# Pool products among the heads, gate products at their end, with a GpSimd copy of the own tokens

**Trace summary.** One profiled execution on the slowest core, in us unless ns is written; L12 is line 12 of the kernel. 1 busy time (PEld: TensorE's weight loads), 2 busy tenths in 40 slices (PEclk: granted clock), 3 DMA queues, 4 the chain that ended last, 5 costly groups with the idle time before them and its releaser, 6 DMA issues.

```text
span 419.3 us, 6231 instructions; the slowest of 8 cores (416.7 to 419.3 us)
## 1 busy us (share of the span) xinstructions
PE 401.5 (96%) x2416; PEld 352.0 (84%) x2416; DVE 301.4 (72%) x417; ACT 255.9 (61%) x369; POOL 3.0 (1%) x11
## 2 busy tenths in 40 slices
PE   2999999999999999999999999999999999999994
PEld 1888888978989898988989989999998878888883
DVE  2568898898777545434555367699997889967983
ACT  3575772784737333332335184699766899787762
POOL 1000001000000000000000000000000000000000
PEclk9999999999999999999999999999999999999998
DMA  6999756691817112201404761499999999999951
GB/s 182 315 335 338 265 142 211 211 295 62 217 46 192 71 52 63 62 0 52 111 2 123 233 207 52 136 298 325 338 335 316 318 344 336 343 286 288 343 208 51
DMA packets 25869, 84.96 MB, mean 203 GB/s; under 512 B 3408, under 2 KB 5072, under 8 KB 25840
## 3 DMA queue, kind: packets, MB, share of 16 engines
q1 hardware_dynamic: 25568, 84.45, 63.4%
q0 software_dynamic: 128, 0.10, 0.1%
q10 hardware_dynamic: 144, 0.01, 0.0%
HBM read 83.98 MB, written 0.57 MB: 202 GB/s over the span
## 4 chain that ended last, share of the span: by engine, by line
PE 80%; DVE 11%; ACT 4%; issue 2%; DMA 1%; ACTq 0%; DVEq 0%
PE lin_ps L1184 21%; PE lin_ps L1173 11%; PE s_ps L1290 9%; PE lin_ps L1210 8%; PE s_ps L1114 5%; PE lin_ps L1267 5%; DVE w_lo L850 4%; PE s_ps L1267 4%; PE s_ps L1231 3%; PE lin_ps L1114 3%; PE tp_ps L1254 2%; PE s_ps L1080 1%; PE tp_ps L1114 1%; PE s_ps L1282 1%; PE tp_ps L1124 1%
## 5 line engine op out<-in xcount | busy, mean ns | idle before, releaser
L850 DVE TENSOR_TENSOR w_lo<-w_raw,w_hi 128x1024 fp32r<-128x1024 f32 (+1 forms) x74 | 87.8, 1213 | 27.0 <-ACT w_hi L703 26.6
L703 ACT ACTIVATE w_hi<-w_raw 128x1024 fp32r<-128x1024 f32 (+1 forms) x74 | 75.3, 1049 | 14.1 <-PE lin_ps L1184 6.7
L1184 PE MATMUL lin_ps<-h_lo,w_hi 128*128 128x512 f32 x128 | 50.8, 397 | 0.0
L1184 PE MATMUL lin_ps<-h_hi,w_lo 128*128 128x512 f32 x128 | 49.9, 390 | 0.0
L1184 PE MATMUL lin_ps<-h_hi,w_hi 128*128 128x512 f32 x128 | 49.9, 390 | 0.0
L1173 PE MATMUL lin_ps<-w_lo,h_hi 128*128 128x256 f32 x128 | 37.0, 289 | 0.0
L1173 PE MATMUL lin_ps<-w_hi,h_hi 128*128 128x256 f32 x128 | 36.2, 283 | 0.0
L1173 PE MATMUL lin_ps<-w_hi,h_lo 128*128 128x256 f32 x128 | 36.2, 283 | 0.0
L765 ACT ACTIVATE k_hi<-k_raw 128x512 fp32r<-128x512 f32 x16 | 10.1, 631 | 35.2 <-DVE k_raw L945 35.2
L1184 PEld LDWEIGHTS lin_ps<-h_lo,w_hi 128*128 128x128 f32 x128 | 24.0, 188 | 6.5 <-issue 1.4
L1184 PEld LDWEIGHTS lin_ps<-h_hi,w_lo 128*128 128x128 f32 x128 | 24.0, 188 | 5.1
(11 more groups left out here) (331 smaller groups left out, 1021.5 us busy)
## 6 DMA issues: line engine op xcount, KB each, us to landing
w_raw<-in_weights SPq DMA_DIRECT2D x78, 512.0 KB, 6.7
w_raw_val<-in_weights SPq DMA_DIRECT2D x16, 512.0 KB, 17.6
w_raw_map<-in_weights SPq DMA_DIRECT2D x13, 512.0 KB, 18.5
w_raw_own<-in_weights SPq DMA_DIRECT2D x9, 512.0 KB, 19.5
x_tok<-in_x SPq DMA_DIRECT2D x8, 512.0 KB, 18.9
x_raw<-in_x_t SPq DMA_DIRECT2D x7, 512.0 KB, 13.3
w_raw_end<-in_weights SPq DMA_DIRECT2D x6, 512.0 KB, 19.2
scale_bc<-in_weights SPq DMA_DIRECT2D x3, 512.0 KB, 18.6
```

The source lines that it names most:

```text
L703: act.activation(unit(u, 0)[:, c], raw_unit(u)[:, c], ACT.Copy).then_inc(w_hi_ready, 1)
L850: dve.tensor_tensor(unit(u, 1)[:, c], raw_unit(u)[:, c], f32(unit(u, 0))[:, c], ALU.subtract).then_inc(w_lo_ready, 1)
L1184: ins = pe.matmul(lin_bank(item), unit(units[0], w)[:, cols(k, P)], h_t[x][:, k, cols(half, HALF)], start=(k, w, x) == (0, 0, 1), stop=(k, ...
```

**Old kernel.**

- time, median of 3 runs: 424.73 us (422.0 to 443.5)
- the profiled execution's own time: 421.12 us
- its span: 419.3 us (cores 416.7 to 419.3)
- TensorE (PE) busy: 401.5 us, 96%
- VectorE (DVE) busy: 301.4 us, 72%
- ScalarE (ACT) busy: 255.9 us, 61%
- GpSimd (POOL) busy: 3.0 us, 1%
- bytes moved: 84.96 MB
- chain that ended last: PE 80%, DVE 11%, ACT 4%

**Task.**

```python
h = rms_norm(x, ln_mix_g[l])
proj = h @ w_in[l]
q, k, v, u, gate_logits = jnp.split(proj, splits, axis=-1)
o = diff_attention(q, k, v, rel_bias_table, lam)      # 8 heads, softmax maps A1 - lam * A2
o = rms_norm(o, subln_g[l], SUBLN_EPS) * (1.0 - lambda_init)
y_attn = o.reshape(B, S, ATTN_WIDTH) @ w_proj_attn[l]
y_pool = multiscale_pool(u, w_pool_grp[l], pool_scale[l]) @ w_proj_pool[l]
g_attn, g_pool = jnp.split(jax.nn.sigmoid(gate_logits), N_BRANCHES, axis=-1)
x = x + (g_attn * y_attn + g_pool * y_pool) @ w_out[l]
h = rms_norm(x, ln_mlp_g[l])
x = x + jnp.square(jax.nn.relu(h @ w_mlp_up[l])) @ w_mlp_down[l]
return rms_norm(x, ln_final_g)
```

**Modification.** The `lin.pp` products move from the end of the heads into them, the `lin.ga` products to their end. After the last `lin.pp` product, GpSimd copies the own tokens' columns of h (high and low part, 128x1024 each) into map_t, and `lin.ga` reads them there. TensorE waits for the copy ahead of the last product of keys and values. The rooms over h are free after keys, values, `lin.q` and `lin.gp`; those over map_t after `lin.ga`. The lists ATTENTION and MERGE are reordered.

The end of ATTENTION, from the scores of head 7, and the start of MERGE:

```diff
-    S.7 sq.6 lin.ga.1 e.S.7 w exp.7.1 e.lin.ga.1 w exp.7.0 diff.7 w lin.ga.2 e.lin.ga.2 lin.ga.3 w PT.7 w
-    tp.o.0 e.lin.ga.3 e.PT.7 w lin.pp.0 l.PT.7 w w e.tp.o.0 w l.tp.o.0 gates.ga e.lin.pp.0 w w AV.7 lin.pp.1 e.lin.pp.1 e.AV.7 w
-    o_norm.4.7 sq.7
+    S.7 w e.S.7 exp.7.1 lin.ga.0 e.AV.6 e.lin.ga.0 w
+    exp.7.0 sq.6 diff.7 lin.ga.1 w lin.ga.2 w w e.lin.ga.1 PT.7 tp.o.0 e.PT.7 w l.PT.7 e.lin.ga.2 w lin.ga.3 e.tp.o.0 l.tp.o.0
+    e.lin.ga.3 AV.7 gates.ga e.AV.7 o_norm.4.7 sq.7
 MERGE
-    o_norm.7.8 lin.pp.2 w lin.pp.3 e.lin.pp.2 tp.o.1 w e.lin.pp.3 pre.lin.pa.0 e.tp.o.1 w l.tp.o.1 w pre.lin.pa.1 lin.pa.0 lin.pa.1 w
-    pre.lin.pa.2 w e.lin.pa.0 w w pre.lin.pa.3 lin.pa.2 e.lin.pa.1 w tp.m.0 lin.pa.3 pre.lin.out.0 w e.tp.m.0 l.tp.m.0 e.lin.pa.2
-    tp.m.1 pre.lin.out.1 e.lin.pa.3 w w pre.lin.out.2 e.tp.m.1 lin.out.0 l.tp.m.1 w w w lin.out.1 tp.h2.0 e.lin.out.0 e.lin.out.1 w w
-    e.tp.h2.0 l.tp.h2.0 lin.out.2 w lin.out.3 w e.lin.out.2 e.lin.out.3 w w
+    o_norm.7.8 tp.o.1 pre.lin.pa.0 w w w e.tp.o.1 w pre.lin.pa.1 l.tp.o.1 lin.pa.0 w lin.pa.1 pre.lin.pa.2 w pre.lin.pa.3 w w
+    e.lin.pa.0 e.lin.pa.1 w tp.m.0 lin.pa.2 w lin.pa.3 w pre.lin.out.0 e.tp.m.0 l.tp.m.0 e.lin.pa.2 e.lin.pa.3 tp.m.1 pre.lin.out.1 w w
+    pre.lin.out.2 e.tp.m.1 l.tp.m.1 w w lin.out.0 lin.out.1 tp.h2.0 w e.lin.out.0 e.lin.out.1 w w e.tp.h2.0 l.tp.h2.0 lin.out.2 w
+    lin.out.3 e.lin.out.2 e.lin.out.3 w w w
```

In the rest of ATTENTION the products `lin.gp.2` and `lin.gp.3` come earlier (in heads 2 and 3) and `lin.pp.0` to `lin.pp.3` stand in heads 4 to 6; between `lin.pp.3` and the last value product V.3.7 lie K.7.1, PT.6 and V.3.4 to V.3.6. The code:

```diff
@@ -282,8 +282,8 @@
                 DONE[u] = ("lin_full", LIN[item] + 1)
     keys = [("K", HEADS - 1, half) for half in range(2)]
     values = [("V", HEADS // 2 - 1, t) for t in range(TB)]
-    own = [("lin", w, g) for w in ("q", "gp", "ga") for g in range(NG)]
-    pools = [("lin", "pp", g) for g in range(NG)]
+    own = [("lin", w, g) for w in ("q", "gp") for g in range(NG)]
+    pools = [("lin", "ga", g) for g in range(NG)]
     scores = [("S", HEADS - 1)]
 
     RAW.extend(slots([(RAW_SLOTS, None), (END_RAW, keys + values + own), (MAP_RAW, pools),
@@ -512,6 +512,7 @@
         o_inv = sem("o_inv")
         o_normed = sem("o_normed")
         gate_on = sem("gate_on")
+        own_copied = sem("own_copied")
         m_ready = sem("m_ready")
         mid_squared = sem("mid_squared")
         mid_ssq = sem("mid_ssq")
@@ -572,8 +573,8 @@
 
         def turned(w, part, k):
 
-            return {"map": z_t, "pp": map_t, "pa": o_t, "out": m_t, "up": h2_t}[w][:, part, k] \
-                if w in ("map", "pp", "pa", "out", "up") else h_t[part][:, k, 0:P]
+            return {"map": z_t, "pp": map_t, "ga": map_t, "pa": o_t, "out": m_t, "up": h2_t}[w][:, part, k] \
+                if w in ("map", "pp", "ga", "pa", "out", "up") else h_t[part][:, k, 0:P]
 
         def round_to(item, part):
 
@@ -651,7 +652,7 @@
                 if u in NEAR_AHEAD:
                     load_near(NEAR_AHEAD.index(u))
                 if u == OWN_AHEAD:
-                    sp.wait_ge(lin_full, 1 + max(LIN[i] for i in LIN if i[0] in ("K", "V") or i[1] in ("ga", "pp")))
+                    sp.wait_ge(lin_full, 1 + max(LIN[i] for i in LIN if i[0] in ("K", "V") or i[1] in ("q", "gp")))
                     sp.dma_start(x_own[:, :], x_blocks[0]).then_inc(own_in, 16)
                 if u == FINAL_AHEAD:
                     sp.wait_ge(lin_full, LIN[("up", NF - 3)] + 1)
@@ -692,6 +693,9 @@
             pool.wait_ge(bias_stored, 32)
             for i in range(2):
                 pool.memset(bias[0:CHUNK, i * S + CHUNK:i * S + P], NEG).then_inc(masks_set, 1)
+            pool.wait_ge(lin_full, 1 + max(LIN[("lin", "pp", g)] for g in range(NG)))
+            for part in range(2):
+                pool.tensor_copy(map_t[:, part], f32(h_t[part][:, :, 0:P])).then_inc(own_copied, 1)
 
         @block.scalar
         def _(act):
@@ -1090,6 +1094,8 @@
             def wait_unit(u):
                 pe.wait_ge(w_lo_ready, u + 1)
 
+            last_of_h = max((i for i in LIN if i[0] in ("K", "V")), key=LIN.get)
+
             for item in PLAN:
 
                 if item[0] in ("e", "l"):
@@ -1099,6 +1105,8 @@
                 item = item[1:] if ahead else item
                 kind = item[1] if item[0] == "lin" else item[0]
                 units = units_for(item)
+                if item == last_of_h:
+                    pe.wait_ge(own_copied, 2)
                 if kind == "VX":
 
                     k = item[1]
```

More of the change, by code:

```diff
@@ L104 @@
 ATTENTION = """
[L105 to L116, removed]
@@ L117 @@
-    tp.o.0 e.lin.ga.3 e.PT.7 w lin.pp.0 l.PT.7 w w e.tp.o.0 w l.tp.o.0 gates.ga e.lin.pp.0 w w AV.7 lin.pp.1 e.lin.pp.1 e.AV.7 w
-    o_norm.4.7 sq.7
+    S.0 e.lin.map.3 e.S.0 e.tp.map.0 exp.0.1 exp.0.0 K.1.0 l.tp.map.0 e.K.1.0 tp.map.1 l.K.1.0 diff.0 K.1.1 e.tp.map.1 e.K.1.1 w
+    lin.q.2 PT.0 e.PT.0 l.PT.0 l.K.1.1 e.lin.q.2 l.tp.map.1 w w lin.q.3 e.lin.q.3 AV.0 e.AV.0 sq.0 tp.q.1 e.tp.q.1 S.1 e.S.1 exp.1.1 w
+    K.2.0 K.2.1 exp.1.0 e.K.2.0 l.K.2.0 diff.1 PT.1 e.PT.1 e.K.2.1 l.K.2.1 w w l.PT.1 lin.gp.0 w w lin.gp.1 e.lin.gp.0 w e.lin.gp.1
@@ new lines @@
+    AV.1 S.2 l.tp.q.1 e.AV.1 e.S.2 exp.2.1 K.3.0 e.K.3.0 K.3.1 exp.2.0 l.K.3.0 diff.2 e.K.3.1 PT.2 e.PT.2 l.K.3.1 l.PT.2 w sq.1 V.2.0
+    e.V.2.0 w l.V.2.0 V.2.1 e.V.2.1 AV.2 e.AV.2 V.2.2 l.V.2.1 w e.V.2.2 lin.gp.2 l.V.2.2 e.lin.gp.2 w sq.2 S.3 w K.4.0 e.S.3 exp.3.1
+    exp.3.0 e.K.4.0 diff.3 K.4.1 PT.3 e.K.4.1 e.PT.3 l.K.4.0 l.K.4.1 V.2.3 lin.gp.3 l.PT.3 e.V.2.3 l.V.2.3 e.lin.gp.3 V.2.4 w e.V.2.4 w
+    V.2.5 AV.3 e.AV.3 l.V.2.4 S.4 gates.gp e.V.2.5 l.V.2.5 K.5.0 e.S.4 w exp.4.1 exp.4.0 e.K.5.0 diff.4 l.K.5.0 K.5.1 w e.K.5.1 V.2.6
@@ new lines @@
+    PT.4 sq.3 e.PT.4 l.K.5.1 e.V.2.6 l.V.2.6 V.2.7 e.V.2.7 l.V.2.7 w lin.pp.0 w e.lin.pp.0 w V.3.0 w e.V.3.0 l.V.3.0 V.3.1 l.PT.4 S.5
+    e.S.5 e.V.3.1 AV.4 e.AV.4 l.V.3.1 exp.5.1 K.6.0 e.K.6.0 K.6.1 exp.5.0 diff.5 PT.5 e.PT.5 e.K.6.1 l.PT.5 w l.K.6.0 lin.pp.1 w
+    lin.pp.2 e.lin.pp.1 l.K.6.1 w V.3.2 w sq.4 AV.5 e.lin.pp.2 V.3.3 e.V.3.2 l.V.3.2 S.6 e.S.6 e.V.3.3 exp.6.1 K.7.0 l.V.3.3 w e.K.7.0
+    e.AV.5 w w sq.5 exp.6.0 lin.pp.3 e.lin.pp.3 l.K.7.0 K.7.1 diff.6 e.K.7.1 PT.6 V.3.4 l.K.7.1 e.PT.6 l.PT.6 e.V.3.4 l.V.3.4 V.3.5
@@ L119 @@
+    e.V.3.5 l.V.3.5 V.3.6 o_norm.0.4 e.V.3.6 V.3.7 l.V.3.6 w e.V.3.7 l.V.3.7 AV.6 S.7 w e.S.7 exp.7.1 lin.ga.0 e.AV.6 e.lin.ga.0 w
+    exp.7.0 sq.6 diff.7 lin.ga.1 w lin.ga.2 w w e.lin.ga.1 PT.7 tp.o.0 e.PT.7 w l.PT.7 e.lin.ga.2 w lin.ga.3 e.tp.o.0 l.tp.o.0
+    e.lin.ga.3 AV.7 gates.ga e.AV.7 o_norm.4.7 sq.7
 """
 MERGE = """
-    o_norm.7.8 lin.pp.2 w lin.pp.3 e.lin.pp.2 tp.o.1 w e.lin.pp.3 pre.lin.pa.0 e.tp.o.1 w l.tp.o.1 w pre.lin.pa.1 lin.pa.0 lin.pa.1 w
-    pre.lin.pa.2 w e.lin.pa.0 w w pre.lin.pa.3 lin.pa.2 e.lin.pa.1 w tp.m.0 lin.pa.3 pre.lin.out.0 w e.tp.m.0 l.tp.m.0 e.lin.pa.2
```

**Forecast.** Where the heads end and the branches merge, TensorE was taken to have little left to give and the chain of waits to run on VectorE. Terms +4.5 +1.2 -2.5 gave about +3 us on 424: 427 us, range 420 to 434.

**After the run.** Run time went up by 0.87%.

| | before | after |
|---|---|---|
| time, median of 7 runs | 423.65 us | 426.57 us |
| ratio to before, 95% interval | | 1.0087 [1.0052, 1.0122] |
| the profiled execution's own time | 421.12 us | 427.5 us |
| its span, by core | 416.7 to 419.3 us | 423.3 to 425.7 us |
| granted TensorE clock, by core | 0.995 to 0.998 | 0.988 to 0.995 |

The account below looks back on a forecast made before the run.

Parts of the forecast that it names:

- The exposed chain: Between AV.7 and tp.o.1: last head's eviction, squares, Sqrt and normalisation, no longer hidden by pool products, cost about 4.5 us.
- One split more in the merge: In the merge, VectorE has 16 splits instead of 15 before the same point, costing 1.2 us more.
- The return of 2.5 us through earlier loads and splits: Between head 7's scores and AV.7: rooms free earlier, four or five splits leave, returning at most 2.5 us of idle TensorE.
- The copy, put at nothing: GpSimd's copy has over 10 us of key and value products to hide under; no cost was counted.
- The path on which it ends faster: Merge: earlier splits take VectorE out of its chain altogether and reordered evictions hide the norm; about 420 us.

**Why the prediction was right in its size, and where a step of it failed.**

**The outcome.** Forecast were 427 us, a range of 420 to 434 us, and a chance of 0.80 for a time within 2%; measured were 426.57 us, 0.87% slower (interval 0.52% to 1.22%), about 3.7 us. The main cause is the order of the products. Three pool products, 8.5 us of TensorE's work (72 matmuls; the 24 that the forecast names are those of one product), stood between the last head's products with the values and the transpose of its normalised output. They now stand ahead of both, with nothing in their place. The stretch from the end of those value products to the first addition of the output projection took 30.9 us before and takes 27.1 us now: 8.5 us of work left it and 3.8 us of time did. That one move made in the kernel before, with no copy and no new rooms, cost 1.61% (1.36% to 1.86%), and the stretch took 26.7 us. Of that loss 2.4 us are a wait among the moved products and up to 1.5 us the clock that fell behind it, neither of which is a cost of the change; 3.8 to 4.0 us are left for the move itself.

In the traces the change costs 5.4 us. Measured from a step that both kernels share, the last head's value products end 9.2 us later, 8.3 us for the moved products and 0.9 us for the copy; the transpose then follows 4.0 us behind them instead of 8.7 us, and the first addition 23.1 us behind the transpose instead of 22.2.

**The exposed chain, forecast as about 4.5 us: right in its size.** TensorE sits idle for 3.96 us until the last head is evicted, its root taken and the output scaled. The forecast read this off the kernel before by subtracting the 3.6 us that ScalarE was late there. It had one part wrong: it counted the gates' sigmoid and its table load of 1.28 us into the exposed 4.5 us. In the kernel before that load, at 283.59 us, lies within the 3.6 us that were subtracted; in the kernel after it runs beside the last value products (292.47 us on core 4, which end there at about 294.5 us). The load that is exposed is the one for the Sqrt, also 1.28 us. The Trainium skill, "ScalarE: Activation LUTs", section "What ACT_TABLE_LOAD costs", gives about 1283 ns for the load and a drain of about 1380 ns beside it. The load agrees; for the drain the trace shows no time here, since the load starts 0.02 us after the end of the eviction ahead of it and the root 0.01 us after the load.

**One split more in the merge, forecast as 1.2 us: about right.** From the start of the transpose to the first addition it is 22.2 us before and 23.1 us after, 0.9 us more. VectorE has 16 splits instead of 15 there and two evictions of pool products fewer, and it is busy without a gap in both.

**The return of 2.5 us through earlier loads and splits: this step failed.** The prediction subtracted it as what rooms that come free earlier would give back. The runs show at most 0.2 us ahead of the end of the last value products: without the copy they end 8.3 us later, for 8.5 us of work moved ahead of them. With the gates reading h again and the rooms freed as late as before they end at the same moment, so the rooms give nothing there; behind that point they give at most 0.5 us, by which that kernel's stretch to the first addition is longer. Timed, it was at 1.0096 (1.0078 to 1.0114), beside 1.0087 with the change. What the prediction overlooked is that a return needs TensorE to be waiting where the splits used to be; in the 15.2 us ahead of the end of the last value products it was busy for 14.8 us already (core 0 of the kernel before).

**The copy, put at nothing since it would hide under keys and values: this missed too, by 0.9 us.** Both copies were over by 260.7 us, more than 10 us ahead of the product that waits for them, so that wait costs nothing. But they slow VectorE, and the probabilities of head 6 come late: TensorE waits 0.7 us for them, and does not where the copies are left out. From the shared step to the end of the last value products it is 203.6 us without the copies and 204.5 us with them, on every core. In the timed ratio, 1.0082 (1.0060 to 1.0104) without them, so small a difference cannot be told.

**That the total came out so close was in part luck.** The forecast was +3 us; without the return its terms give 5.7 us, near the 5.4 us of the traces, which hold 0.9 us for the copy. The timed loss, 3.7 us (2.2 to 5.2), is smaller than the traced one. Beside the changed kernel the kernel before had a median of 423.65 us, beside the experiments 420.8 to 422.1 us; why is not known.

**The path on which it ends faster, at 420 us: it didn't come.** The order of the evictions hid nothing of the norm.

**What the prediction took for granted, and the runs did not bear out,** is that the exposed wait is the cost and would come back with it. Without the norm of heads 4 to 7 the wait fell by 2.8 us and the stretch only by 1.3 us, 1.7 us in the mean of the cores (1.0070, 1.0044 to 1.0095): TensorE waited 2.4 us for the low part of the transposed output instead. With VectorE's work on three splits behind the transpose cut to 64 columns nothing came back (1.0091, 1.0059 to 1.0122), since ScalarE rounds the high parts of the same units and was busy throughout. With the low part of the transpose put ahead of the splits the stretch was 1 us longer (1.0157, 1.0133 to 1.0180), for now the products of the merged branches came late. All three together left the stretch at 25.2 us (1.0078, 1.0057 to 1.0099), with a wait of 2.3 us. The reading that fits all of these is that behind the last value products the time is held by the norm's latency and by a queue of splits on ScalarE and VectorE of nearly the same length, and the three pool products had been the work that TensorE did beside them. How much of it is ScalarE's queue alone was not tried; no run shortened the high parts, so this reading is argued from the traces and not shown by a run that frees the stretch. The transfers are not the limit by these traces: on the core that was read, none of the three engines' waits there ends with one.

**What to carry to other kernels.**

A product that stands between the start of a long chain and the step that waits for the chain fills a wait. Moved ahead to where its engine is already full, it takes nearly its own duration there (8.3 of 8.5 us here), and the stretch that it leaves gives back only what the chain allows (3.8 us here). Count the work of every engine in the stretch that it leaves: here TensorE was busy for 29.4 us and VectorE for 30.7 us of a stretch of 30.9, and with 8.5 us of TensorE's work less it still took 27.1. A wait that a trace shows is no price list either: taking 2.8 us of it away moved 2.4 us to the next step in the list. So before calling a wait the cost, look for what would have to be ready right behind it.

**What the runs showed of the hardware.**

**The clock falls behind the wait.** On core 2 of the kernel after, TensorE was idle from 293.2 to 297.2 us; the granted clock in the stretches from there (columns as above):

```profile
292.00:297.00 5.00, 1.23 (x12) 1.08 (x10) 3.08 (x9) 4.93 (x9) 0.00 (x0) 1.00 0.96 338
297.00:299.00 2.00, 1.81 (x9) 1.82 (x10) 1.98 (x3) 2.00 (x4) 0.00 (x0) 0.57 1.02 358
299.00:301.00 2.00, 2.00 (x12) 2.00 (x12) 2.00 (x3) 2.00 (x4) 0.00 (x0) 0.58 1.00 367
301.00:303.00 2.00, 1.72 (x15) 1.55 (x14) 2.00 (x3) 1.99 (x3) 0.00 (x0) 1.00 1.05 344
```

The means of 0.57 and 0.58 over 4 us are the lower of its two levels, 1.2 instead of 2.4 GHz, for about 3.4 us (an estimate, with 0.5 for the lower level). In the busy 2 us from 299 us, 12 matmuls go through, where at the upper level 19 go through (2 us of the kernel with norm, order and splits changed together). The mean clock of a core was 0.988 to 0.995 instead of 0.995 to 0.998, so some cores stayed low longer than others after the same 4.0 us. From 297 to 303 us it was 0.75 on core 3 and 0.50 on core 4:

```profile
297.00:303.00 6.00, 4.58 (x22) 4.58 (x23) 5.92 (x10) 5.97 (x9) 0.00 (x0) 0.50 0.99 334
```

The Trainium skill, "TensorE: Matmul & The Clock Gate", section "What's actually happening", says that the clock is gated down after idle time and let up again by activity; the rows agree.

In the kernel after, the slow clock cost nothing that can be seen: from the end of the value products to the first addition all eight cores took 27.0 to 27.1 us, core 4 too. At full clock TensorE would probably have waited in its place: for the low part of the transpose it waited 0.3 us on core 2, where the kernel without the norm, whose clock was at 1.00 up to there, waited 2.4 us.

Elsewhere the fall was paid for. In the kernel without the norm all cores waited the same 2.4 us; on core 5 the clock stayed up behind it, on core 2 it fell:

```profile
298.00:302.00 4.00, 3.63 (x30) 3.66 (x31) 4.00 (x5) 2.60 (x4) 0.00 (x0) 1.00 0.98 335
...
298.00:302.00 4.00, 1.70 (x8) 1.73 (x9) 4.00 (x5) 3.06 (x4) 0.00 (x0) 0.73 0.99 348
```

From the end of the value products to the first addition it took 24.8 us on core 5 and 25.8 us on core 2. With only the pool products moved, in the kernel before, the fall behind a wait of 2.4 us cost 1.5 us on six cores.

**A copy on GpSimd slowed VectorE's steps that read two tiles of SBUF.** On core 4 of the kernel after, GpSimd:

```profile
256.93 1.81 POOL L698 CAST map_t<-h_hi 128x1024 fp32r<-128x1024 f32 x1 [187.04 <-PE lin_ps L1218]
258.69 2.04 POOL L698 CAST map_t<-h_lo 128x1024 fp32r<-128x1024 f32 x1
```

and VectorE at the same time:

```profile
258.05 1.77 DVE L854 TENSOR_TENSOR w_lo<-w_raw,w_hi 128x1024 fp32r<-128x1024 f32 x1 [0.21 <-ACT w_hi L707]
259.74 0.41 DVE L987 TENSOR_TENSOR gate_p<-lin_ps,gate_p 128x256 f32<-128x256 f32 x1
260.07 1.19 DVE L1062 TENSOR_TENSOR k_lo<-k_raw,k_hi 128x512 fp32r<-128x512 f32 x1
```

The split took 1.77 us and the low part of the keys 1.19 us; the same two steps on core 4 of the kernel without the copies took 1.23 and 0.68 us. The gate's product, which reads PSUM and one tile, took its usual 0.41 us. Both slow steps began while a copy ran and ended (259.8 and 261.3 us) about where their usual length from the end of that copy (258.7 and 260.7 us) would put them. A split that began at 256.61 us, 0.3 us ahead of the first copy, took its usual 1.23 us. The Trainium skill, "SBUF — State Buffer", section "Who interferes with whom", says that a VectorE instruction with two SBUF inputs contends with a GpSimd instruction that reads SBUF, and that one with at most one such input doesn't; the rows agree.
